# First modulation of a two-layer diffusion step by chunks of features, and two modulation chunks moved from gates to heads

## The edit

The weights of the first modulation are laid out by chunks of 128 output features (shift and scale of the chunk together), again 1 MB each. For each chunk TensorE sums into four row groups of one bank, ScalarE copies them, and two small matmuls with a 0/1 vector both add the groups and turn the rows; VectorE then forms `mod` and `am1` of that chunk alone and modulates it. The columns take chunk c-3 when the sums are at chunk c. All tokens are turned before the first sum; they are loaded ahead of the weights, on the same queue, in two parts. The decays and their exponential are computed behind the chunks and the split of slabs 2 and 3. In layer 0, heads 1 and 2 each compute one modulation chunk more, and the gates two fewer. Cut to its core:

```diff
@@ -34,7 +34,7 @@
 ADA_RING = 4
-HEADS_ADA, LAST_ADA = 17, 32
+HEADS_ADA, LAST_ADA = (19, 17), 32
 SEVEN, SIX = 2, 6
...
@@ -166,7 +166,8 @@
         gm1 = fixed("gm1", [P, DEPTH, KD, 2])
         gm2 = fixed("gm2", [P, DEPTH, KD, 2])
         epsc = fixed("epsc", [P, 1])
-        cc = fixed("cc", [P, KD, 2])
+        cc = at("cc", [P, KD, 32], csb_at)
+        mrows = [at(f"mrows{i}", [P, 2 * P], csb_at + KD * 32 * 4 + i * 2 * P * 4) for i in range(2)]
         flag = fixed("flag", [P, 1])
         flag_a = fixed("flag_a", [P, 1])
         ss1, rt1, rr1, ss2, rt2, rr2 = (fixed(n, [P, TILES]) for n in ("ss1", "rt1", "rr1", "ss2", "rt2", "rr2"))
@@ -274,8 +275,7 @@
         xt = at("xt", [P, KD, T], Z)
-        wf = [at(f"first{k}", [P, 2 * D], k * 2 * D * 4) if k < 5 else u0(f"first{k}", [P, 2 * D]) for k in range(KD)]
-        mrows = u0("mrows", [P, 512])
+        wf = [at(f"first{c}", [P, KD, 2 * P], (2 - c) * B - KD * 2 * P * 4) if c < 2 else u0(f"first{c}", [P, KD, 2 * P]) for c in range(KD)]
         m1 = Map(B)
...
@@ -440,7 +441,7 @@
         ada_slot, ada_turn, ada_prior = [], [], []
         last, uses = [-1] * ADA_RING, [0] * ADA_RING
         for i in range(DEPTH * ADA - 2 * KD):
-            beside = (i if i < FIRST_ADA else i - FIRST_ADA) < HEADS_ADA
+            beside = i < HEADS_ADA[0] if i < FIRST_ADA else i - FIRST_ADA < HEADS_ADA[1]
             s_ = min(range(2, ADA_RING) if beside else range(ADA_RING), key=lambda n: last[n])
             uses[s_] += 1
             ada_slot.append(s_); ada_turn.append(uses[s_]); ada_prior.append(last[s_])
@@ -541,43 +542,53 @@
-            pe.wait_ge(const_set, 1)
+            def first_sums(c):
+
+                pe.wait_ge(first_in[c], 16)
+                if c == 0:
+                    pe.wait_ge(tr_free, TILES)
+                    pe.wait_ge(zv_ready, TILES)
+                if c >= 2:
+                    pe.wait_ge(rows_ready, c - 1)
+                for k in range(KD):
+                    g = k % 4 * 32
+                    mm = pe.matmul(sc[c % 2][g:g + 32, 0:2 * P], cc[:, k, :], wf[c][:, k, :], start=k < 4, stop=k >= 4)
+                mm.then_inc(sums_ready, 1)
+
+            def turn_rows(c):
+
+                pe.wait_ge(rows_ready, c + 1)
+                if c >= 2:
+                    pe.wait_ge(first_mod, c - 1)
+                for a in range(2):
+                    mm = pe.matmul(tp[c % 2][:, 2 * a:2 * a + 2], mrows[c % 2][:, a * P:(a + 1) * P], zpos[:, 2:4], start=True, stop=True)
+                mm.then_inc(turned, 1)
+
+            pe.wait_ge(early_in, EARLY)
+            for _ in range(TILES):
+                turn_tile()
             pe.wait_ge(cc_ready, 1)
-            for k in range(KD):
-                pe.wait_ge(first_in[k], 16)
-                for n in range(4):
-                    mm = pe.matmul(unit[0][32 * n:32 * n + 2, 0, :], cc[:, k, :], wf[k][:, n * 512:(n + 1) * 512],
-                                   start=k == 0, stop=k == KD - 1)
-                if k == 4:
-                    pe.wait_ge(early_in, EARLY)
-                for _ in range((0, 0, 0, 0, 2, 2, 1, 0)[k]):
-                    turn_tile()
-            mm.then_inc(sums_ready, 1)
-            for half in range(2):
-                pe.wait_ge(rows_1, half + 1)
-                if half:
-                    pe.wait_ge(rows_2, 1)
-                for c in range(KD * half, KD * half + KD):
-                    rows = slice(c // 4 * 32, c // 4 * 32 + 2)
-                    mm = pe.transpose(unit[1 - half][:, c // 4 % 2, c % 4 * 2:c % 4 * 2 + 2], mrows[rows, c % 4 * P:(c % 4 + 1) * P], ident[rows, rows])
-            mm.then_inc(turned, 1)
-
-            def two_columns():
-
-                units = []
-                for _ in range(2):
-                    w, _, _ = slab(P)
-                    units.append((U.take(), w))
-                    U.add()
-                for k in range(KD):
+            units = []
+            for c in range(KD + 3):
+                if c < KD:
+                    first_sums(c)
+                if 1 <= c <= KD:
+                    turn_rows(c - 1)
+                if c == 3:
+                    for _ in range(2):
+                        w, _, _ = slab(P)
+                        units.append((U.take(), w))
+                        U.add()
+                if c >= 3:
+                    k = c - 3
                     pe.wait_ge(hm0_ready, k + 1)
                     for u, w in units:
                         for h in range(2):
                             mm = product(u[:, h, 0:HALF], w(k), [t[:, k, h * HALF:(h + 1) * HALF] for t in (hmh, hml)], k == 0, k == KD - 1)
                         if k == KD - 1:
                             mm.then_inc(unit_ready, 1)
-                for n in range(2):
-                    slab_done.append((unit_ready, U.count - 1 + n))
+            for n in range(2):
+                slab_done.append((unit_ready, U.count - 1 + n))
             for l in range(DEPTH):
                 def turn_head():
...
@@ -943,19 +952,20 @@
                 sp.dma_start(raw[slot[i]][:, :], w_main[i]).then_inc(w_in[slot[i]], 16)
             sp.dma_start(cc[:, :, :], ccol).then_inc(cv_load, 16)
-            for k in range(KD):
-                if k == KD - 1:
+            for i, ts in enumerate((slice(0, 2), slice(2, TILES))):
+                sp.dma_start(x[:, ts, :], x_in[:, ts, :]).then_inc(x_part[i], 16)
+            for c in range(KD):
+                if c == 3:
                     for i in range(2):
                         weights(i)
-                sp.dma_start(wf[k][:, :], w_first[k]).then_inc(first_in[k], 16)
+                sp.dma_start(wf[c][:, :, :], w_first[c]).then_inc(first_in[c], 16)
             for i in range(2, SLABS):
                 weights(i)
         @block.gpsimd
         def _(g):
             g.memset(epsc[:, :], EPS).then_inc(const_set, 1)
-            g.dma_start(x[:, :, :], x_in).then_inc(x_back, 16)
-            for to, of in ((lt[:, 5, :], decay), (ident[:, :], ident_in), (par[:, :, :], params), (zpos[:, :], zpos_in)):
+            for to, of in ((ident[:, :], ident_in), (lt[:, 5, :], decay), (par[:, :, :], params), (zpos[:, :], zpos_in)):
                 g.dma_start(to, of).then_inc(early_in, 16)
             g.wait_ge(first_in[KD - 1], 16)
@@ -987,11 +997,11 @@
                     g.wait_ge(s0_ready, h)
                     g.dma_start(s0r[:, :, :], state_in[h]).then_inc(s0_in, 16)
                     if h % RH:
-                        modulation(7 if h % RH == 1 else 5)
+                        modulation((7, 5, 5)[h % RH - 1] + (1 if l == 0 and h % RH < 3 else 0))
                     g.wait_ge(st_ready, h + 1)
                     g.dma_start(state_out[h], st[:, :, :]).then_inc(st_saved, 16)
                 g.wait_ge(yret_ready, (l + 1) * RH)
-                modulation((FIRST_ADA - 14 if l == 0 else LAST_ADA) - HEADS_ADA)
+                modulation(FIRST_ADA - 12 - HEADS_ADA[0] if l == 0 else LAST_ADA - HEADS_ADA[1])
                 g.wait_ge(merged_ready, l * 2 * KD + KD)
                 g.dma_start(cvr[:, :], ctx_v[l]).then_inc(cv_in, 16)
@@ -1012,7 +1022,7 @@
                     g.wait_ge(pt_done, 6 * NPAIR)
                     g.wait_ge(av_free, 4 * NPAIR)
-                    modulation(10)
+                    modulation(8)
                 def gains_on_all(which):
@@ -1110,27 +1120,34 @@
             act.wait_ge(cv_load, 16)
             act.activation(cc[:, :, :], cc[:, :, :], ACT.Silu).then_inc(cc_ready, 1)
             act.wait_ge(const_set, 1)
-            act.wait_ge(x_back, 16)
-            for t in range(TILES):
-                root(x[:, t, :], xu[:, t, :], ss2, rt2, t)
-            act.wait_ge(lg_z, 1)
-            act.activation(lt[:, 0, :], lt[:, 1, :], ACT.Exp, scale=-1.0).then_inc(lg_e, 1)
-            for t in range(TILES):
-                if t == TILES - 1:
-                    split(2)
+            def features_first(t):
+
                 act.wait_ge(tr_ready, t + 1)
                 act.activation(xt[:, 0:4, t * P:(t + 1) * P], banks(t)[0][:, :].rearrange("p (c n) -> p c n", c=4), ACT.Copy)\
                    .then_inc(tr_free, 1)
                 tiles.add()
-            act.wait_ge(sums_ready, 1)
-            for n in range(3):
-                a = act.activation(mrows[32 * n:32 * n + 2, :], unit[0][32 * n:32 * n + 2, 0, :], ACT.Copy)
-                if n:
-                    a.then_inc(rows_1, 1)
-            for c in range(KD):
-                act.wait_ge(z_ready, c + 1)
-                act.activation(hmh[:, c, :], xt[:, c, :], ACT.Copy).then_inc(zh_ready, 1)
+
+            for t in range(TILES):
+                if t in (0, 2):
+                    act.wait_ge(x_part[t // 2], 16)
+                root(x[:, t, :], xu[:, t, :], ss2, rt2, t)
+                if t >= 2:
+                    features_first(t - 2)
+            features_first(3)
             split(2)
+            features_first(4)
+            for c in range(KD + 1):
```

(68 more changed lines are left out.)

## The program it belongs to

```python
def adaln(cvec, w_ada, b_ada):                      # w_ada: 1024 x 6144
    return jnp.split(jax.nn.silu(cvec) @ w_ada + b_ada, 6, axis=-1)

def modulate(h, shift, scale):
    return h * (1 + scale[:, None, :]) + shift[:, None, :]

# per layer l
sh1, sc1, g1, sh2, sc2, g2 = adaln(c, w_ada[l], b_ada[l])
hm = modulate(rmsnorm(x, norm_pre_mix[l]), sh1, sc1)
rq, rk, rv, rg, nq, nk, nv = project_in(hm, w_in[l])      # then retention heads with decays
log_g = jax.nn.log_sigmoid(ret_decay_logit[l])
...
x = block_tail(...)                                       # gates, w_o, SwiGLU
```

## The kernel as it stood

| | us |
|---|---|
| median of 3 runs | 2217.85 |
| lowest and highest | 2212.18, 2220.09 |
| the profiled execution's own time | 2210.01 |
| its span | 2208.2 |
| TensorE matmul busy (97%) | 2135.4 |
| VectorE busy (71%) | 1561.2 |
| ScalarE busy (42%) | 923.9 |
| mean granted TensorE clock | 0.99 |

### Its profile

The page is one execution under the profiler, slowest core; times in us unless marked ns, Lnnn a source line. Parts: engine busy times, 40 slices in busy tenths (PEclk is TensorE's granted clock), DMA queues, the critical chain, the costliest instruction groups (busy, mean ns, idle before and its releaser), DMA issues. The chain is left out here.

```text
span 2208.2 us, 34111 instructions
## 1 busy us (share of the span) xinstructions
PE 2135.4 (97%) x14080; PEld 2026.6 (92%) x14080; DVE 1561.2 (71%) x2459; ACT 923.9 (42%) x1454; POOL 112.4 (5%) x208
## 2 busy tenths in 40 slices
PE   5999999999999999999979999999999999999997
PEld 3999999999888999999879999999999899999996
DVE  5677766477756887787777776655755558787885
ACT  4644432376234433332365544225653434333332
POOL 1000000110010000000000000110100000000000
PEclk9999999999999999999989999999999999999998
DMA  7333244233444222222423332542233412222223
GB/s 281 117 108 114 91 155 151 95 98 135 143 113 154 76 77 87 86 77 89 150 110 115 115 115 82 173 149 76 91 109 78 178 49 77 86 77 90 83 77 134
DMA packets 62955, 246.22 MB, mean 112 GB/s; under 512 B 8080, under 2 KB 8112, under 8 KB 60240
## 3 DMA queue, kind: packets, MB, share of 16 engines
q1 hardware_dynamic: 41040, 153.12, 20.8%
q0 software_dynamic: 21760, 90.91, 11.8%
HBM read 230.34 MB, written 13.66 MB: 110 GB/s over the span
## 5 line engine op out<-in xcount | busy, mean ns | idle before, releaser
L467 PE MATMUL unit<-hmh,wh 128*128 128x320 f32 x1152 | 347.5, 309 | 1.4 <-DVE sig L1974 1.1
L1493 DVE TENSOR_TENSOR wl<-raw,wh 128x1024 fp32r<-128x1024 f32 x204 | 246.7, 1221 | 142.5 <-ACT wh L1071 139.6
L468 PE MATMUL unit<-hml,wh 128*128 128x320 f32 x1152 | 346.9, 309 | 0.0
L470 PE MATMUL unit<-hmh,wl 128*128 128x320 f32 x1152 | 262.6, 309 | 0.0
L1071 ACT ACTIVATE wh<-raw 128x1024 fp32r<-128x1024 f32 x204 | 209.7, 1050 | 121.1 <-DMA raw<-w_main 121.1
L1595 DVE CUSTOM_DVE_ANT_0 junk<-ada,csb,par 128x1024 f32<-128x1024 f32 x160 | 205.5, 1285 | 30.0 <-DMA ada<-w_ada 10.3
L467 PEld LDWEIGHTS unit<-hmh,wh 128*128 128x128 f32 x1152 | 216.3, 188 | 3.0 <-issue 2.3
L468 PEld LDWEIGHTS unit<-hml,wh 128*128 128x128 f32 x1152 | 216.3, 188 | 0.7
L455 PE MATMUL unit<-wh,hmh 128*128 128x256 f32 (+1 forms) x640 | 201.5, 315 | 5.9 <-DVE t L1519 3.8
L457 PE MATMUL unit<-wh,hml 128*128 128x256 f32 (+1 forms) x640 | 200.0, 313 | 0.0
L456 PE MATMUL unit<-wl,hmh 128*128 128x256 f32 (+1 forms) x640 | 199.8, 312 | 0.0
(11 more groups left out here) (435 smaller groups left out, 5300.3 us busy)
## 6 DMA issues: line engine op xcount, KB each, us to landing
raw<-w_main SPq DMA_DIRECT2D x276, 512.0 KB, 4.1
ada<-w_ada POOLq DMA_DIRECT2D x80, 512.0 KB, 4.4
first<-w_first SPq DMA_DIRECT2D x8, 1024.0 KB, 19.7
x<-x_keep POOLq DMA_DIRECT2D x3, 2560.0 KB, 9.4
bias<-biases POOLq DMA_DIRECT2D x32, 192.0 KB, 2.7
x<-x POOLq DMA_DIRECT2D x2, 2560.0 KB, 12.2
x_keep<-x POOLq DMA_DIRECT2D x10, 512.0 KB, 2.9
bias<-biases POOLq DMA_DIRECT2D x16, 256.0 KB, 4.0
```

Of the source, the lines that this page charges most:

```text
L467: pe.matmul(u[:, h, 0:n], a[0], xs[h][0], start=f, stop=False)
L468: pe.matmul(u[:, h, 0:n], a[0], xs[h][1], start=False, stop=False)
L470: mm = pe.matmul(u[:, h, 0:n], a[1], xs[h][0], start=False, stop=z)
L1493: dve.tensor_tensor(wl[slot[i]][:, :], raw[slot[i]][:, :], f32(wh[slot[i]][:, :]), ALU.subtract)\
```

## Expected

The start was bounded by two chains ending together, TensorE's columns and VectorE's table with ScalarE's freeing of the accumulator. 2217.85 + 3.5 (start) - 4.5 (gates) gave about 2217 us, no change; range 2206 to 2226 us.

## Measured

New time over old: 1.0061, so slower.

| | before | after |
|---|---|---|
| median of 4 runs, us | 2216.51 | 2228.52 |
| lowest and highest | 2212.18, 2220.09 | 2223.51, 2234.28 |
| span of the profiled execution | 2208.2 | 2221.7 |
| TensorE matmul busy | 2135.4 | 2140.7 |
| mean granted TensorE clock | 0.99 | 0.988 |

The ratio is 1.0061 with a 95% interval of 1.0042 to 1.0080: slower by 0.6%, some 13.5 us, outside the predicted range.

The account below looks back on a forecast made before the run.

Parts of the forecast that it names:

- a gain in the gates (4.5 us): Gates: two waits of TensorE on VectorE, 5.5 us in all, stand behind chunks that move to the heads; 4.5 us back.
- The mechanism of the start: Start: columns end some 5 us sooner, but decays, 4.3 us once hidden, delay the free accumulator to 58 to 63 us.
- 3.5 us together: Start: accumulator freed 0 to 5 us later, plus about 2 us if idle TensorE restarts at half clock; taken as 3.5.
- The bounds in the prediction: Start: loss of 0 to 5 us from the later accumulator, and about 2 us from TensorE restarting at half clock.
- priced a chunk's sums at either clock: Start: a chunk's sums on TensorE cost 1.9 us at the low clock and 1.0 at the high one.
- where the trace shows no wait of TensorE: Heads: the chunks moved there from the gates meet no TensorE wait in the trace; no loss was counted.
- The rival for a slower kernel: Start and gates: late half-clock sums, decays wholly exposed, no gates gain, 2230 us; chance 0.12 for slower by over 0.5%.
- a start 5 us sooner: Faster rival, start: chain keeps up with weights, last chunk ends near 41 us, about 2207 us; chance 0.18 for over 0.5%.

## Review

### Why the prediction was wrong

The forecast was no change, 2217 us, as the sum of a loss at the start (3.5 us) and a gain in the gates (4.5 us), with nothing lost in the heads. Measured was 2228.52 us against 2216.51, ratio 1.0061, above the range of 2206 to 2226 us.

**The main cause is the new start.** With the two moved chunks put back and only the new start left, the kernel takes 1.0058 of the time before, about 12.8 us; with only the chunks moved it takes 1.0023, about 5.1 us. The two sum to more than the 13.5 us of the whole change, but their intervals (8.0 to 17.7 and 2.7 to 7.3 us) allow for it. The forecast had 3.5 us lost for the start and 4.5 us gained for the chunks, so each of its two terms missed by 9 to 10 us.

- *The mechanism of the start was right.* The prediction said that the columns would be done earlier to no avail, because the accumulators come free only behind the decays, the table and the exponentials. So it was: the columns ended at 53.6 instead of 57.4 us, the decays lay bare from 53.1 to 57.3 us, and the accumulator came free at 62.9 instead of 58.1 us, at the upper end of the 58 to 63 us that it gave. Computing the decays ahead of the chunks, with all else equal and TensorE kept busy, takes 4.6 us off the time (2221.21 against 2216.59 us).
- *The size taken for it was too small: the term "3.5 us together".* In the changed kernel's own trace the start costs 6.9 us by the end of head 0: 4.8 us until the first value matmul, and 2.1 us since TensorE, idle for 9.4 us before it, does the first of the values at half clock. The bounds in the prediction (0 to 5, and 2 for the clock) held that, but the middle was taken.
- *What the sum did not hold at all is the half clock ahead of the columns.* The prediction priced a chunk's sums at either clock, rightly (a chunk took 1.93 us at a granted clock of 0.50 and 1.07 at 1.00), but its sum has no term for the low one. All sums now wait for the last turned token tile and stand behind 4.6 us without work for TensorE. The clock fell to half there: in the changed kernel until 27 us, and in a run of it with the decays computed ahead of the chunks until near 40 us, with the chunk loop 5 us later than where the same early decays met a short phase. In the kernel before, the sums waited for the weights, and TensorE was at half clock behind its wait for the first columns instead (0.50 from 42 to 46 us). Filling the gap with eight matmuls brought the new start from 1.0058 to 1.0042, and the new start with early decays from 1.0042 to 1.0018, and took the spread of the runs from 19 to 5 us and from 14 to 6 us. The intervals of the ratios overlap in the first pair, so this rests mostly on the second. How many executions of the plain new start have the long phase is not shown: neither of its two traces does.
- *The heads: the step that failed outright.* The prediction put two chunks into them at no cost, "where the trace shows no wait of TensorE". A stage without a wait need not have room. Each chunk is two reductions of 1.28 us, and they were put between the split of two slabs and the last score block, right ahead of the only work that TensorE needs next. In the kernel before, VectorE took that block up 0.2 us after its scores and had its low part done 0.06 us before TensorE began on it, with no recorded wait and no room either. With the chunk in front, TensorE waited 2.8 us in head 1 and again in head 2. In the changed kernel it went to half clock behind both waits, and heads 1 to 3 lost 8.7 us; with the chunks moved alone it did so behind the second only, and 7.2 us were lost by the end of head 3.
- *The gates: right by the waits, the size less sure.* 4.5 us were expected back. The waits there fell from 5.5 to 0.7 us, and the lag of the changed kernel from 15.6 to 9.8 us; with the chunks moved alone, from 7.2 to 3.0. But with the gates as before the lag over the same stretch also moved, between 1.5 us up (only the new start) and 3.7 us down (the same with early decays and TensorE busy). The stretch ends behind a residual in which the executions differ. At ScalarE's last copy of a gate, ahead of it (598.7 us in the kernel before), the lag had fallen by 4.4 us in the changed kernel and by 3.9 us with the chunks moved alone, against 0.5 to 0.8 us in three kernels with the gates as before and 2.4 us in the fourth.

By the trace of the changed kernel the terms are thus +6.9 at the start, +8.7 in the heads, -5.9 in the gates, and +3.8 in what follows; the prediction had +3.5, 0 and -4.5. Had the heads alone been priced, the sum would have been slower by some 8 us, 2225.6 us, still inside the range.

The rival for a slower kernel had sums at half clock, the decays wholly exposed and no gain in the gates, at 2230 us and outside the stated range. Its first two parts came. The gates did give their time back, and the loss in the heads, which it did not have, took it away again, so that 2230 lies near the measured time partly by luck. The two rivals do not add up by their own terms either: 5 us at the start and 2 us for the clock make 2224.9 us, with no price said for the late sums, and a start 5 us sooner with 4.5 us back makes 2208.4, not 2207.

The Trainium skill, in "TensorE: Matmul & The Clock Gate", section "HAM oscillation — how this bites in real kernels", says that a wait between bursts of matmuls can drop TensorE to half clock so that the next burst starts cold, and counts as the cost half of the time at the low clock. The traces here agree: the clock read 0.50 and 0.65 in the two stretches of 2 us from 160 us on, behind the wait in head 1, which is 1.0 + 0.7 = 1.7 us of speed missing, and the lag grew by 4.2 us over head 2, where the wait itself is 2.8, and by 1.7 us over head 3, which has no such wait of its own. It did not happen at every wait: with the chunks moved alone, the clock read 1.00 behind the first wait of 2.8 us.

What stays open: with early decays and TensorE busy, the new start still takes 1.0018. Its trace has a lag of 3.1 us after head 0, where TensorE waits 5.1 us for the accumulator and restarts at half clock, and the table starts at 53.7 us, 1.2 us later than before, because the last chunk is still split near 50 us; an earlier last chunk was not tried.

Also open is the residual of layer 1, where the program is the same in all kernels. Between 1687 and 1722 us the profiled executions lose 3.1 us against that of before in the changed kernel and 3.9 to 9.6 us in the others, 9.6 of them in the kernel with the old start and only the chunks moved. TensorE's wait on `hml` there is 0.2 us in the kernel before, 2.0 us in the changed kernel and up to 7.5 us in the others, and behind the waits of 7.0 and 7.5 us the granted clock read 0.50. No run was made for it. So the spread of the runs is not the start's alone: by the traces the start can differ by 5 us from execution to execution and this residual by 6.5. With the new start alone the runs give 12.8 us and the trace, of the fastest of six, 6.8; where the others lose more was not traced. Single traces are read here by their stages, and the whole by the medians.

### What to carry to other kernels

Work that was hidden is not free where it is put next: before a calculation is moved behind a loop, follow the resource that the next stage needs (here an accumulator, freed by ScalarE behind a table that needs the decays), not the engine that runs ahead. Zero recorded waits on a stage say that it fits now, not that it has room (here 0.06 us): look at how long the filler stands in front of the next operation that the busy engine asks for, and put fillers behind that operation. A gap of a few microseconds ahead of an exposed chain of short matmuls can cost as much again in clock, and not the same in every run; where runs begin to spread, look at the clock by stretches, in more than one execution.

### What the runs showed of the hardware that was not expected

The half clock can outlast much work. In the run with early decays the granted clock was 0.50 from 24 to 38 us although TensorE was recorded busy for 13.7 of those 14 us, with sums of 32 stationary columns, two-column turns and, from 34 us, dense columns; in three other executions of the new start it was back at full speed by 28 us. And a wait of the same length need not bring the half clock: of six waits of 2.8 us for the low part of the scores, in three kernels, five were followed by a granted clock of 0.50 and one by 1.00. Eight added matmuls of 128x512 took 7.0 us at full clock, 0.88 us each.
